# FFN in four hidden-dimension passes with two weight buffers, in a two-layer hybrid decoder trunk

**Profile.** How to read it: one execution, slowest core, us unless ns; L and a number is a source line. 1 busy time by engine, 2 the same in 40 slices (tenths; PEclk the granted TensorE clock), 3 DMA queues, 4 the chain that set the end, 5 groups by cost and what they waited for, 6 DMA issues and landing times.

```text
span 6292.3 us, 61093 instructions; the slowest of 8 cores (6169.3 to 6292.3 us)
## 1 busy us (share of the span) xinstructions
PE 3749.0 (60%) x18802; PEld 1781.7 (28%) x19070; DVE 2120.4 (34%) x3092; ACT 1494.2 (24%) x2605; POOL 945.9 (15%) x581
## 2 busy tenths in 40 slices
PE   5137785899234444344556663768753984347688
PEld 2024442444111111122323321333321431123233
DVE  1137771121656666435645321211111002211122
ACT  0235552212122222123433001211012321112012
POOL 0210000000333333200000221121111002211211
PEclk8568887999555555655555886889876996667677
DMA  7223223442211111365443544134342022231331
GB/s 213 64 41 61 56 79 108 116 117 84 74 53 48 50 54 55 55 192 157 118 148 111 162 139 84 57 79 124 102 166 41 27 61 80 78 88 54 74 98 55
DMA packets 451853, 569.93 MB, mean 91 GB/s; under 512 B 205712, under 2 KB 324432, under 8 KB 440272
## 3 DMA queue, kind: packets, MB, share of 16 engines
q1 hardware_dynamic: 395296, 488.83, 24.5%
q0 software_dynamic: 56240, 77.17, 7.5%
HBM read 445.19 MB, written 188.97 MB: 101 GB/s over the span
## 4 chain that ended last, share of the span: by engine, by line
PE 50%; DVE 14%; DMA 13%; issue 8%; ACT 6%; POOL 6%; SPq 1%; DVEq 0%; ACTq 0%; POOLq 0%
PE pff_u L188 16%; PE pf2d_u L188 6%; PE pfc_u L188 5%; PE pf2a_u L188 5%; DVE H_u L205 3%; PE pf_u L188 3%; DMA OA<-ost_u 3%; PE modps_u L188 3%; DMA Wu_u<-ffn_w_up 2%; PE pf2b_u L188 2%; DVE yacc_u L205 2%; DVE Pbl_u L205 2%; PE p_seg_u L188 2%; POOL xw_u L205 1%; PE p_o_u L188 1%
## 5 line engine op out<-in xcount | busy, mean ns | idle before, releaser
L188 PE MATMUL pff_u<-hTf_u,Wg_u 128*128 128x512 bf16 (+1 forms) x1547 | 374.6, 385 | 107.5 <-DMA hTf_u<-HTF 102.0
L188 PE MATMUL p_seg_u<-Dm_u,ustr_s_u 128*128 128x512 f32 x272 | 230.0, 969 | 310.7 <-POOL Dm_u L205 208.9
L188 PE MATMUL pff_u<-hTf_u,Wu_u 128*128 128x512 bf16 (+1 forms) x1561 | 371.7, 382 | 8.4 <-DMA Wu_u<-ffn_w_up 6.3
L188 PE MATMUL pf2a_u<-hT_u,Wc_u 128*128 128x512 bf16 x1494 | 355.4, 397 | 19.9 <-DMA Wc_u<-hy_w_in 16.2
L202 ACT ACTIVATE Ptl_u<-p_s_u 128x512 f32<-128x512 f32 (+2 forms) x552 | 265.6, 483 | 427.6 <-DVE ost_u L224 160.7
L188 PE MATMUL pff_u<-Wd_u,hid_u 128*128 128x512 bf16 x1421 | 354.5, 413 | 14.2 <-DVE hid_u L205 11.5
L205 DVE TENSOR_TENSOR hid_u<-sgl_u,pff_u 128x512 bf16<-128x512 f32 (+1 forms) x198 | 127.1, 644 | 651.0 <-PE pff_u L188 613.3
L218 DVE SCALAR_TENSOR_TENSOR acc_u<-raw_u,cw_u,acc_u 128x2048 f32<-128x2048 f32 x144 | 338.6, 2351 | 15.0
L205 DVE TENSOR_TENSOR Pbl_u<-Ptl_u,Ep_u 128x512 bf16<-128x512 f32 (+2 forms) x552 | 296.5, 537 | 106.4 <-ACT Ptl_u L202 104.8
L188 PE MATMUL p_o_u<-VAg_u,Pbl_u 128*128 128x65 bf16 (+2 forms) x1952 | 195.9, 235 | 211.8 <-DVE Pbl_u L205 191.5
L188 PE MATMUL pf2d_u<-hT_u,Wq_u 128*128 128x512 bf16 (+1 forms) x1442 | 287.6, 360 | 20.4 <-DMA Wq_u<-hy_w_in 18.7
(11 more groups left out here) (185 smaller groups left out, 5520.3 us busy)
## 6 DMA issues: line engine op xcount, KB each, us to landing
adaw_u<-ada_w SPq DMA_DIRECT2D x24, 2048.0 KB, 16.9
oa_u<-OA SPq DMA_DIRECT2D x102, 260.0 KB, 7.1
OA<-ost_u SPq DMA_DIRECT2D x392, 65.0 KB, 2.1
xt_u<-xe SPq DMA_DIRECT2D x49, 512.0 KB, 5.5
Kp_u<-Kd SPq DMA_DIRECT2D x24, 1024.0 KB, 6.9
XSB<-stg_u SPq DMA_DIRECT2D x80, 256.0 KB, 2.6
xsb_u<-XSB SPq DMA_DIRECT2D x32, 640.0 KB, 6.2
VAg_u<-VA SPq DMA_DIRECT2D x74, 264.0 KB, 7.2
```

The costliest lines, as they stand in the source:

```text
L188: lambda eh: eh.matmul(out.ap, lhsT.ap, rhs.ap, start=start, stop=stop), inc=stop)
```

**Starting point.**

| what | value |
|---|---|
| time, median of two runs | 6239.47 us |
| time of the profiled execution | 6293.84 us |
| its span on the slowest core | 6292.3 us (all cores 6169.3 to 6292.3 us) |
| TensorE matmul, busy | 3749.0 us (60%) |
| VectorE, busy | 2120.4 us (34%) |
| ScalarE, busy | 1494.2 us (24%) |
| GpSimd, busy | 945.9 us (15%) |
| matmuls of gate, up and down (pff) | 374.6, 371.7 and 354.5 us |
| HBM read, written | 445.19 MB, 188.97 MB |

**Task.**

```python
def swiglu(h, wg, wu, wd):
    return (jax.nn.silu(h @ wg) * (h @ wu)) @ wd
...
        h = rms_norm(x, norm_ffn_g[i]) * (1 + sc2) + sh2
        x = x + g2 * swiglu(h, ffn_w_gate[i], ffn_w_up[i], ffn_w_down[i])
    return rms_norm(x, final_norm_g)
```

**Patch.** The FFN goes over the hidden dimension in four passes, of 6, 6, 5 and 5 tiles. There are two sets of weight buffers, and `wl(q)` loads the weights of pass q into set q % 2. `wl(0)` and `wl(1)` are both issued before the first pass; at the start of pass 1 `wl(2)` is issued, at the start of pass 2 `wl(3)`. The barrier at the end of each pass stays. Passes 1 and 2 read XMID and write it again, and passes 1 to 3 read HTF.

```diff
-            for ps_ in range(2):
-                f0 = ps_ * 11
+            FTS = [(0, 6), (6, 6), (12, 5), (17, 5)]
+            esw = ExitStack()
+            esw.__enter__()
+            Wg2 = [mk.sb(esw, "Wg%d" % i, [128, 8, 768], BF16) for i in range(2)]
+            Wu2 = [mk.sb(esw, "Wu%d" % i, [128, 8, 768], BF16) for i in range(2)]
+            Wd2 = [mk.sb(esw, "Wd%d" % i, [128, 6, D], BF16) for i in range(2)]
+
+            def wl(q):
+                f0, nf = FTS[q]
+                c0 = f0 * 128
+                hc = nf * 64
+                for i in range(2):
+                    mk.dma(Wg2[q % 2][:, :, i * hc:(i + 1) * hc], wg_l[:, :, c0 + i * hc:c0 + (i + 1) * hc], q="pool")
+                    mk.dma(Wu2[q % 2][:, :, i * hc:(i + 1) * hc], wu_l[:, :, c0 + i * hc:c0 + (i + 1) * hc], q="pool")
+                mk.dma(Wd2[q % 2][:, 0:nf, :], wd_l[:, f0:f0 + nf, :], q="pool")
+
+            wl(0)
+            for ps_ in range(4):
+                f0, NF = FTS[ps_]
+                if ps_ + 1 < 4:
+                    wl(ps_ + 1)
+                Wg, Wu, Wd = Wg2[ps_ % 2], Wu2[ps_ % 2], Wd2[ps_ % 2]
                 with ExitStack() as es:
-                    Wg = mk.sb(es, "Wg", [128, 8, 1408], BF16)
-                    Wu = mk.sb(es, "Wu", [128, 8, 1408], BF16)
-                    Wd = mk.sb(es, "Wd", [128, 11, D], BF16)
-                    for i in range(2):
-                        mk.dma(Wg[:, :, i * 704:(i + 1) * 704], wg_l[:, :, f0 * 128 + i * 704:f0 * 128 + (i + 1) * 704], q="pool")
-                        mk.dma(Wu[:, :, i * 704:(i + 1) * 704], wu_l[:, :, f0 * 128 + i * 704:f0 * 128 + (i + 1) * 704], q="pool")
-                    mk.dma(Wd[:, 0:6, :], wd_l[:, f0:f0 + 6, :], q="pool")
-                    mk.dma(Wd[:, 6:11, :], wd_l[:, f0 + 6:f0 + 11, :], q="pool")
...
-                        for ft in range(11):
+                        for ft in range(NF):
...
-                                for ft in range(11):
+                                for ft in range(NF):
...
-                            if ps_ == 0:
+                            if ps_ < 3:
                                 mk.dma(U(XMID)[row, :], xn)
```

More of the change, by code:

```diff
@@ L519, in ffn @@
                     hTf = [mk.sb(es, "hTf%d" % i, [128, 8, TG * 128], BF16) for i in range(2)]
-                    hid = [mk.sb(es, "hid%d" % i, [128, 11, TG * 128], BF16) for i in range(2)]
+                    hid = [mk.sb(es, "hid%d" % i, [128, 6, TG * 128], BF16) for i in range(2)]
                     sgl = [mk.sb(es, "sgl%d" % i, [128, TG * 128], F32) for i in range(2)]
@@ L523, in ffn @@
                     xnf = [mk.sb(es, "xnf%d" % i, [128, D], F32) for i in range(2)]
-                    if final and ps_ == 1:
+                    if final and ps_ == 3:
                         fng_b = mk.sb(es, "fng_b", [128, D], F32)
@@ L570, in f_DN @@
                                 p = pf()
-                                for ft in range(11):
+                                for ft in range(NF):
                                     mk.mm(p, hid_[:, ft, i * 128:(i + 1) * 128], Wd[:, ft, c2 * 512:(c2 + 1) * 512],
-                                          start=(ft == 0), stop=(ft == 10))
+                                          start=(ft == 0), stop=(ft == NF - 1))
                                 t_ = tmpf[c2]
@@ L594, in ffn @@
                     mk.barrier()
+            esw.close()
         def conformer(mod):
```

**Predicted.** TensorE was taken to set the pace in both FFN layers, waiting at pass starts. Terms of +50, +6, +8 and +4 us gave about 68 us a layer, 136 for two: 6375 us; predicted 6370 us, range 6290 to 6450.

**After the run.** The kernel now needs 2.6% more time.

The four-pass kernel takes 6397.6 us (6378.7 to 6405.7) against 6239.5 us before. The ratio is 1.0255 with a 95% interval of 1.0241 to 1.0269, that is 2.6% or some 160 us slower.

What follows compares the result with a forecast made beforehand.

Steps and rivals of the forecast that it cites:

- The edges: Pass starts behind the barrier, both FFN layers: three instead of one, 100 us for 50, so +50 us a layer.
- 40 us at an edge with a prefetch, 20 us without: Pass starts: about 40 us at each of two where weights collide with small loads, 20 us at the last.
- the issue of the xg loads: Start of layer 0's second pass, before: hTf stands behind four xg loads, whose issue alone took 23.4 us.
- The prefetch hides nothing: Pass starts: next weights are still requested right there, ahead of small loads, so two of three keep the collision.
- The cool clock: First matmuls after each pass-start wait run slower, 3.54 us for eight against 1.89 later; about +6 us a layer.
- The layer start: GpSimd's weight requests ahead of the first norm: ten transfers instead of six, no gain, about +8 us a layer.
- Twice the turns and the residual: Gate/up to down, twice as many turns, and the residual's extra XMID round trips, mostly hidden: +4 us a layer.
- The step that failed: Residual's extra XMID round trips in the FFN passes: mostly hidden, within +4 us; both layers given about 68 us each.
- The way to the other side: Shorter weight rows let small loads through, pass starts cost 20 us instead of 50, layer start shortens: about 6225 us.

**Why the prediction was right, and where its terms were off.**

The prediction was 6370 us, slower, with a range of 6290 to 6450 us and even odds of more than 2%; the kernel took 6397.6 us, 2.6% slower. The direction and the main cause held, and the prediction fell short by 28 us. Within 2% had been given 0.45, so how far it went was hardly foreseen. An FFN is gone through in passes over its hidden width; the start of a pass, behind the barrier, is called an edge here.

- **The edges, the main cause.** It was said that a pass's start waits for small loads and not for weights, so that two more passes a layer add about 50 us each layer. Measured: TensorE's waits there, before the change with 7.6 us for weights among them, went from 57.5 to 112.7 us in layer 0 and from 51.8 to 106.2 us in layer 1, 110 of the 160 us. Requesting the transposed activations (hTf) ahead of the four residual loads (xg), with nothing else changed, brought the six waits of both layers from 218.9 to 78.6 us and the kernel from 6397.6 to 6315.5 us (one execution). With the prefetch moved behind the first group as well it took 6272.6 us, 0.7% above the kernel before.
- **40 us at an edge with a prefetch, 20 us without.** Measured in layer 0: 43.9 and 43.5 us with, 25.3 us without, and much the same in layer 1. Well over half of the first is therefore there without any collision: 6 us of drain of the pass before, 12.8 us of four xg loads, and 6.5 us of hTf. Moving the prefetch alone behind the first group gave 23 to 25 us at those edges, which shows that the rest is the collision.
- **What was called the issue of the xg loads, 23.4 us, was misread.** It is waiting: the kernel's helper holds each load until the one before it into the same tile has landed. In the change SyncE waited so for 20.2 of the 21.7 us ahead of hTf, and a load by itself took the queue 0.32 us. The delay was counted rightly in the edges, as it was taken from the trace, but its cause is in the kernel and not in the queue. No run took these waits out, so what four loads in flight together would have cost is open.
- **The prefetch hides nothing.** That it would gain nothing at the edge was the base of the sum. Four passes that each load their own weights at their start took 6377.6 us in the profiled execution and 6453.9 us in another, so in the first of these 138 us of the slowdown are there without the prefetch, and over the eight cores its FFNs take 6 us less than with it. The prefetch cures nothing that these times show.
- **The cool clock, put at 6 us a layer.** TensorE's own time for the FFN matmuls rose by 4.4 us in layer 0 (499.5 to 503.9 us) and by 12.8 us in layer 1 (471.0 to 483.8 us). In layer 1 most of this is in the last pass: 117.7 us for 480 matmuls at a mean granted clock of 0.83, against 106.8 us at 0.86 in the pass before it.
- **The layer start, put at 8 us.** It was said that ten weight transfers ahead of the first norm cost more than six. From the first weight request to the first norm it took 50.8 us in layer 0 against 52.4 us on the same core before, and the wait for the first norm changed by -1.5 us in layer 0 and +4.0 us in layer 1. With only five transfers ahead of the norm (the prefetch moved behind the first group) the start of layer 0, to the first gate matmul, fell from 80 to 55 us. So the requests ahead of the norm do cost, but the term was overrated. GpSimd waits where the second half of a weight tile is held until the first half has landed, some 42 of the 50.8 us, and the smaller transfers landed faster (gate weights in 9.7 us at the median, 17.7 us before).
- **Twice the turns and the residual, put at 4 us a layer.** The waits at the turn from gate and up to down matmuls (for hid, their input) grew by 9.8 and 8.7 us, about 1 us for each group and pass.
- **The step that failed.** The residual's extra work was called mostly hidden in every pass, and both layers were given the same sum. Layer 0 met it, 68 us forecast and 68.7 us measured, but by errors that cancel: the start was about 9 us and the clock 2 us less than their terms, the edges 5 us and the turns 6 us more. Layer 1 grew by 106.1 us. Its last pass carries the final norm, which makes the residual a chain over TensorE, VectorE, GpSimd and ScalarE of 6.9 us for each token tile. Before, 22 down matmuls stood beside a tile (4.8 us), now ten do (2.2 us at full clock), so the chain falls further behind in every group. TensorE then waits until tmpf, the down result times the gate vector, can be written and PSUM comes free (1.2 us before, 19.7 us after), and its granted clock in this pass is 0.83, against 0.89 without the norm. Without the norm the last pass is 57.0 us shorter in the changed kernel and 26.4 us shorter in the one before: 31 us of the slowdown, about what the forecast lacked.
- **The way to the other side**, that short weight rows would let the small loads through in 20 us an edge, did not come: 38 to 44 us at the edges with a prefetch, 25 and 27 us at those without.

The parts that are shown by undoing them are the edges and the final norm. With both edge cures 33 to 44 us remain, and they are a balance: on core 6 the waits at edges and for the norms are 51 us less than before the change, the waits for tmpf and hid and the busy time of the FFN matmuls 106 us more. This is read from the waits only; no run took them apart. Nor did any run leave out the barrier between the passes, or the helper's waits between loads into one tile.

**What to carry to other kernels.**

Splitting a loop into more passes with a barrier between them multiplies whatever the first operation behind the barrier waits for; read that wait before the split, and look at which transfer ends it. Double-buffering pays for the transfer that is waited for: the Trainium skill, Trainium Kernel Development and Optimization, section Best Practices, advises it so that transfers overlap compute; here it was given to the weights, while TensorE waited for activations that stood behind other loads of the same queue, and asking for them first was worth 82 us. Where a queue seems slow to issue, look at what it waits for: a dependency that is kept by whole tile makes loads into its slices go one by one, 20.2 of 21.7 us here. Work that was hidden beside a long accumulation (here 22 matmuls) has to be priced again when the accumulation is cut.

**What was not expected.**

- A small load requested first is nearly free of the collision, even when megabytes of weights are requested in the same microsecond: hTf landed within 5.4 us when it was ahead of xg (the prefetch began 0.2 us later), and took 16.2 us when it came 22 us later, in the middle of the stream.
- Four loads of 512 KB into slices of one tile kept their queue for 12.7 us with no other traffic, and for 21.7 us beside the weights, and what followed them in the queue paid for it. Nearly all of it is the kernel's own waits, each load for the landing of the one before; the request itself took 0.32 us.
- GpSimd is held by the same kind of wait: with ten weight requests ahead of the first norm it waited 24.0 us at the eighth of them, the second half of a gate tile, for the first half to land. With the prefetch requested later, TensorE waited 14.0 and 16.9 us instead of 8.3 us for two later norms. GpSimd had its requests out by then; the norm was waiting for its input, which landed late beside the weights.
